# Later loading of tables, and rows of a softmax and of a norm moved from GpSimd to VectorE

### Which function is being tuned?

```python
for l in range(DEPTH):                      # DEPTH = 2
    x = x + 0.5 * swiglu_ffn(rms_norm(x, norm_ffn1[l]), ffn1_up[l], ffn1_down[l])   # d_ff = 2816
    h = rms_norm(x, norm_mix[l])
    x_pool, q_lat, kv_lat, k_rope, gate_logits = split(h @ w_in[l])
    gates = sigmoid(gate_logits + b_gate[l])
    branch_a = causal_multiscale_pool(x_pool, pool_maps[l], pool_scale[l]) @ w_pool_proj[l]
    branch_b = mla_attention(q_lat, kv_lat, k_rope, cos, sin, ...) @ w_attn_proj[l]  # 8 heads, causal
    x = x + (gates[0] * branch_a + gates[1] * branch_b) @ w_out[l]
    x = x + 0.5 * swiglu_ffn(rms_norm(x, norm_ffn2[l]), ffn2_up[l], ffn2_down[l])
return rms_norm(x, final_norm)
```

### Which lines change?

GpSimd waits for both row blocks of the first four chunks (`act_done`, 4 * TB) before it issues the tables. `last_quarter` is gone from GpSimd, and `update` on VectorE multiplies all four quarters by the gain. VectorE's `scale_first` becomes `scale`, for pairs 0, 2 and 3; GpSimd keeps pair 1. In the lists of VectorE and ScalarE some splits and copies around pairs 2 and 3 change places.

```diff
@@ -483,6 +483,7 @@
             pool.memset(neg_one[:, :], -1.0).then_inc(exponent_set, 1)
             def load_tables():
 
+                pool.wait_ge(act_done.sem, act_done.upto(0, 4 * TB))
                 pool.dma_start(rotary, c_rotary).then_inc(pos_landed, 16)
                 pool.dma_start(pos_row_i, positions[0:1, :].to_broadcast([P, S])).then_inc(pos_landed, 16)
                 with nc.allow_non_contiguous_dma(reason="256 positions"):
@@ -561,13 +562,6 @@
                 pool.tensor_tensor(both, both, rot_f.unsqueeze(1).to_broadcast([P, 2, S]),
                                    ALU.mult).then_inc(rope_done.sem, 1)
 
-            def last_quarter(L, s):
-
-                pool.wait_ge(gain_landed, (L * 3 + s) * 16)
-                pool.wait_ge(x_ready.sem, x_ready.upto(L, quarter(s, 1, 1)))
-                pool.tensor_tensor(xs[:, 1, half(1)], x[:, 1, half(1)], gain[:, half(1)],
-                                   ALU.mult).then_inc(normed_late[1].sem, 1)
-
             def next_gain(L, s):
 
                 pool.wait_ge(normed.sem, normed.upto(L, normed_count(s, TB - 1)))
@@ -583,7 +577,6 @@
                 for t in range(TB):
                     broadcast(gates[:, t, :], b_gate[bass.ds(L, 1), :], bias_landed)
                 next_gain(L, 0)
-                last_quarter(L, 1)
                 next_gain(L, 1)
                 norm_rsqrt(L, 1)
                 for i in range(2):
@@ -598,9 +591,6 @@
                 rope(L, 2)
                 normalise(L, 1)
                 rope(L, 3)
-                normalise(L, 2)
-                normalise(L, 3)
-                last_quarter(L, 2)
                 next_gain(L, 2)
                 norm_rsqrt(L, 2)
 
@@ -623,7 +613,6 @@
             for L in range(DEPTH):
                 rest(L)
                 if L < DEPTH - 1:
-                    last_quarter(L, 3)
                     norm_rsqrt(L, 3)
                 else:
                     last_rows()
@@ -869,11 +858,11 @@
                 operands(L, 3, (KN,))
                 split_mix(L, 24)
                 probs(L, 1)
+                operands(L, 3, (QRO,))
                 split_mix(L, 25)
-                operands(L, 3, (QRO,))
                 softmax(L, 2)
+                heads_out(L, 1)
                 operands(L, 3, (VV,))
-                heads_out(L, 1)
                 probs(L, 2)
                 split_mix(L, 26)
                 softmax(L, 3)
@@ -977,9 +966,8 @@
                 bank = 2 * t + h
                 mul_add(x[:, t, half(h)], psum[:, bank, :], 1.0 if s == 2 else 0.5,
                         x[:, t, half(h)]).then_inc(x_ready.sem, 1)
-                if h == 0 or t == 0:
-                    dve.wait_ge(x_ready.sem, x_ready.upto(L, quarter(s, h, t)))
-                    times(xs[:, t, half(h)], x[:, t, half(h)], gain[:, half(h)]).then_inc(normed_sem(h, t), 1)
+                dve.wait_ge(x_ready.sem, x_ready.upto(L, quarter(s, h, t)))
+                times(xs[:, t, half(h)], x[:, t, half(h)], gain[:, half(h)]).then_inc(normed_sem(h, t), 1)
 
             def normed_sem(h, t):
                 return normed_late[t].sem if h else normed.sem
@@ -1251,11 +1239,11 @@
                         src = rope_rows(p)
                     low(L, part_hi, part_count(p, part), flat(pair(p, part), 1), src, flat(pair(p, part), 0), part_lo)
 
-            def scale_first(L):
-                row, st = scores[:, 0, :], stat2[:, 0, :]
-                dve.wait_ge(exp_done.sem, exp_done.upto(L, 1))
+            def scale(L, p):
+                row, st = scores[:, p % 2, :], stat2[:, p % 2, :]
+                dve.wait_ge(exp_done.sem, exp_done.upto(L, p + 1))
                 dve.reciprocal(st[:, 12:16], st[:, 8:12]).then_inc(inv_done.sem, 1)
-                dve.wait_ge(inv_done.sem, inv_done.upto(L, 1))
+                dve.wait_ge(inv_done.sem, inv_done.upto(L, p + 1))
                 for i, cols in enumerate(ROWS):
                     last = dve.tensor_scalar(row[:, cols], row[:, cols], st[:, 12 + i:13 + i], None, ALU.mult)
                 last.then_inc(prob_done.sem, 1)
@@ -1347,7 +1335,7 @@
                 split_mix(L, 20)
                 maxima(L, 0)
                 operands(L, 1, (KN, VV, QRO))
-                scale_first(L)
+                scale(L, 0)
                 split_mix(L, 21)
                 operands(L, 2, (QN,))
                 split_mix(L, 22)
@@ -1361,14 +1349,17 @@
                 split_mix(L, 24)
                 probs(L, 1)
                 maxima(L, 2)
+                operands(L, 3, (QRO,))
+                scale(L, 2)
+                heads_out(L, 1)
+                operands(L, 3, (VV,))
                 split_mix(L, 25)
-                operands(L, 3, (QRO, VV))
-                heads_out(L, 1)
                 dve.wait_ge(gate_sig.sem, gate_sig.upto(L, 4 * TB))
                 gate_a(L, 0)
                 probs(L, 2)
                 maxima(L, 3)
                 split_mix(L, 26)
+                scale(L, 3)
                 heads_out(L, 2)
                 probs(L, 3)
                 gate_a(L, 1)
```

### What did one profiled run look like?

The page is one execution under the profiler, slowest core; times in us unless marked ns, Lnnn a source line. Parts: engine busy times, 40 slices in busy tenths (PEclk is TensorE's granted clock), DMA queues, the critical chain, the costliest instruction groups (busy, mean ns, idle before and its releaser), DMA issues.

```text
span 1124.8 us, 14588 instructions
## 1 busy us (share of the span) xinstructions
PE 1110.4 (99%) x5449; PEld 933.1 (83%) x5449; DVE 647.9 (58%) x658; ACT 535.7 (48%) x616; POOL 116.6 (10%) x110
## 2 busy tenths in 40 slices
PE   9999999999999999999999999999999999999997
PEld 6788888988988888888888888888899888888885
DVE  4555545766866554554574454566669576445454
ACT  4444443555844544444454444436477445444442
POOL 2890000200320100000020000011003101000000
PEclk9999999999999999999999999999999999999999
DMA  8868564653535566555576556538445355655641
GB/s 260 269 207 283 186 199 140 212 182 120 198 115 176 178 205 204 175 184 201 180 242 226 180 186 199 181 101 272 135 140 194 143 179 181 198 183 184 199 165 38
DMA packets 140214, 208.07 MB, mean 185 GB/s; under 512 B 5160, under 2 KB 103600, under 8 KB 139664
## 3 DMA queue, kind: packets, MB, share of 16 engines
q1 hardware_dynamic: 137616, 197.16, 53.7%
q0 software_dynamic: 2128, 9.80, 2.5%
q10 hardware_dynamic: 432, 0.59, 0.2%
HBM read 206.48 MB, written 1.05 MB: 184 GB/s over the span
## 4 chain that ended last, share of the span: by engine, by line
PE 92%; DVE 2%; ACT 2%; DMA 2%; POOL 1%; issue 1%; SPq 0%; POOLq 0%; DVEq 0%; ACTq 0%
PE psum L1408 29%; PE psum L1410 29%; PE psum L1409 29%; DMA raw<-ffn_up_dram 2%; PE psum L1499 2%; PE psum L1426 1%; DVE w_lo L952 1%; ACT w_hi L642 1%; POOL xs L568 0%; PE psum L1641 0%; DVE xT L952 0%; PE psum L1490 0%; POOL scores L555 0%; DVE x L946 0%; ACT scores L781 0%
## 5 line engine op out<-in xcount | busy, mean ns | idle before, releaser
L952 DVE TENSOR_TENSOR w_lo<-raw,w_hi 128x2048 fp32r<-128x2048 f32 (+6 forms) x208 | 431.1, 2079 | 265.2 <-ACT w_hi L642 264.9
L642 ACT ACTIVATE w_hi<-raw 128x2048 fp32r<-128x2048 f32 (+5 forms) x204 | 355.2, 1748 | 184.0 <-PE psum L1410 163.0
L1408 PE MATMUL psum<-w_hi,xT 128*128 128x512 f32 (+2 forms) x984 | 385.7, 392 | 1.2 <-DVE scores L1147 1.2
L1410 PE MATMUL psum<-w_hi,xT 128*128 128x512 f32 (+2 forms) x984 | 379.6, 386 | 0.0
L1409 PE MATMUL psum<-w_lo,xT 128*128 128x512 f32 (+2 forms) x984 | 379.0, 385 | 0.0
L1410 PEld LDWEIGHTS psum<-w_hi,xT 128*128 128x128 f32 x984 | 184.7, 188 | 36.9
L1408 PEld LDWEIGHTS psum<-w_hi,xT 128*128 128x128 f32 x984 | 184.9, 188 | 36.4 <-DVE scores L1147 1.7
L1409 PEld LDWEIGHTS psum<-w_lo,xT 128*128 128x128 f32 x984 | 185.0, 188 | 34.3 <-issue 0.2
L1408 PE MATMUL psum<-w_hi,small_T 128*128 128x512 f32 x352 | 137.7, 391 | 0.5 <-DVE small_T L952 0.5
L1410 PE MATMUL psum<-w_hi,small_T 128*128 128x512 f32 x352 | 137.1, 389 | 0.0
L1409 PE MATMUL psum<-w_lo,small_T 128*128 128x512 f32 x352 | 137.0, 389 | 0.0
(11 more groups left out here) (194 smaller groups left out, 964.9 us busy)
## 6 DMA issues: line engine op xcount, KB each, us to landing
raw<-ffn_up_dram SPq DMA_DIRECT2D x172, 512.0 KB, 4.6
raw<-ffn_down_dram SPq DMA_DIRECT2D x44, 1024.0 KB, 4.8
raw<-w_in_dram SPq DMA_DIRECT2D x20, 1024.0 KB, 5.4
raw<-w_attn_proj_dram SPq DMA_DIRECT2D x8, 1024.0 KB, 5.1
raw<-w_out_dram SPq DMA_DIRECT2D x8, 1024.0 KB, 5.1
raw<-w_uq_dram SPq DMA_DIRECT2D x8, 576.0 KB, 4.0
gates<-b_gate_dram POOLq DMA_DIRECT2D x4, 1024.0 KB, 8.7
raw<-w_ukv_dram SPq DMA_DIRECT2D x8, 512.0 KB, 3.8
```

The costliest lines, as they stand in the source:

```text
L642: last = act.activation(dst(w_hi[:, r, :]), src(raw[:, r, :]), ACT.Copy)
L952: return dve.tensor_tensor(dst, a, b, ALU.subtract)
L1408: nc.tensor.matmul(dst, a_hi, b_hi, start=first, stop=False)
L1410: return nc.tensor.matmul(dst, a_lo, b_hi, start=False, stop=last)
```

### What were the times without the change?

| | before |
|---|---|
| median of 3 runs | 1124.88 us |
| profiled execution, its own time | 1126.62 us |
| its span | 1124.8 us |
| busy: TensorE, VectorE, ScalarE, GpSimd | 1110.4, 647.9, 535.7, 116.6 us |
| chain that ended last: TensorE's share | 92% |
| TensorE's mean granted clock | 0.998 |
| 0 to 80 us: DMA of the weight queue, of GpSimd's queue | 17.31 MB, 1.81 MB |
| ScalarE's two waits for `raw` that end at 29.77 and 37.03 us | 4.62, 4.86 us |
| GpSimd: tables issued, angles and window copied | 19.08 to 23.6 us, 31.20 to 81.5 us |

### What was expected?

TensorE, busy for 1110.4 of 1124.8 us, was taken to bound the kernel; gains of 2.4 (start) + 1.6 (third pair) + 0.5 (norm) = 4.5 us gave 1120.4 us, predicted as 1120.5 us, range 1118.6 to 1123.2.

### What happened to the run time?

New time over old: 0.9956, so close to no change.

| | before | after |
|---|---|---|
| median | 1124.59 us (6 runs, 1123.84 to 1127.35) | 1120.23 us (6 runs, 1119.98 to 1120.47) |
| ratio after / before | | 0.9956, 95% interval 0.9945 to 0.9967 |
| profiled execution, its span | 1126.62, 1124.8 us | 1120.28, 1118.5 us |
| busy: TensorE, VectorE, ScalarE, GpSimd | 1110.4, 647.9, 535.7, 116.6 us | 1108.5, 653.4, 536.3, 94.0 us |

By the medians the kernel is 4.36 us faster (their quotient is 0.9961; the ratio in the table is the recorded one, with its interval). The spans differ by more, 6.3 us, because the profiled execution of before was itself 2.0 us above its median.

The account below looks back on a forecast made before the run.

Parts of the forecast that it names:

- The start: First hidden transposes: with tables issued after the fourth chunk, weights land some 5 us sooner; gain 2.4 us.
- the later load: Tables issued near 72 us: meets a weight stream with slack; angles still end near 130 us, long before the mixer.
- The strongest way to the other side: Tables stall the weight loop at 72 us, VectorE's queue holds TensorE 1 us longer per mixer: about 1128 us; slower 0.06.
- The third pair of heads: Mixer: TensorE's 1.2 us wait per layer for GpSimd's scaling goes; gain 0.6 to 1.2 per layer, 1.6 us in all.
- the give-back: Mixer, fourth pair: VectorE's longer queue may let the next transposes come only 0.6 us earlier rather than 1.2.
- The norm: Last quarter of rows: TensorE's 0.3 us wait per layer goes, then VectorE's split, 0.7 us later, is next; gain 0.5 us.

### Why was the prediction nearly exact in the sum and off in its terms?

**The main cause.** Two gains in different places. The tables no longer share the DMA engines with the first weights: with only GpSimd's wait ahead of the tables added, the kernel took 1122.58 us against 1124.4 before. And TensorE no longer stands 1.24 us in each mixer behind GpSimd's scaling of the third pair of heads: with everything changed but the tables' wait, which leaves the scaling, the order of the lists and the norm, the kernel took 1122.19 us. 1.8 and 2.2 us make 4.0 of the 4.36 measured.

**The start, forecast at 2.4 us.** The first weights were to land some 5 us sooner, and the whole loss between the hidden transposes of the first two chunks was to come back. The mechanism was right: between these transposes the profiled execution of before lost 2.36 us to the loop's step, and after it loses none (16.81 us). The two splits of ScalarE that had stood longest for weights start 3.5 and 7.8 us sooner, counted from the first of these transposes. It is the transfer that costs: with the tables loaded early and only GpSimd's arithmetic put off, the kernel took 1124.66 us and TensorE still stood 1.8 us. The tables alone give 1.8 us, not 2.4. What was mis-sized is that the loss was read from one execution, and it differs between them: these transposes are 18.73, 18.87, 19.17 and 20.77 us apart in the four traces that load the tables early, and 16.81 in all four that load them late. That the later load would meet slack held: the tables were issued at 67.5 us, the angles and the window were done at 127.9, and neither TensorE nor ScalarE waits for weights there. The strongest way to the other side, in which the tables stall the weight loop again, did not come: between 62 and 79 us the DMA share is 0.76 (0.59 before), and where it is full for some 2 us at a time (69 to 71 and 75 to 77 us) TensorE stays busy. Between 30 and 36 us of the execution after (DMA share 1.00) the engines moved 359 GB/s, at which 1.81 MB are 5.0 us. The Trainium skill, "SBUF — State Buffer", section "A bandwidth-pool intuition that's wrong (but worth ruling out)", gives about 358 GB/s between HBM and one core. This stretch agrees with it; a shorter one, from 69 to 71 us with the tables in it, shows 389 GB/s, above the page's figure.

**The third pair of heads, forecast at 0.6 to 1.2 us per mixer and 1.6 in all.** Measured in the traces: 1.04 us per mixer at the third pair (pair 2, counted from 0) and 0.03 at the fourth, 2.1 in all. The step that failed is the give-back: VectorE's longer queue was to hold the fourth pair's transposes by some 0.6 us. It did not; from the third pair's transposes to the fourth's it is 10.38 us before and 10.35 after, as VectorE ends the heads at 324.50 and TensorE comes at 324.73. The prediction also took the wait for a matter of the scaling alone. It is as much one of order: with all but two columns of GpSimd's multiply of that pair left out TensorE still waited 0.6 us for VectorE's heads, and with VectorE scaling, but behind the long split as its list had it before, the kernel took 1123.12 us, 2.9 over the changed one. Only scaling and order together bring the pair to where TensorE has nothing left to wait for but 0.2 us.

**The norm, forecast at 0.5 us in all.** TensorE was to lose its wait for GpSimd's last quarter of rows and then to wait for VectorE's split. The reason was right, the size less than half: TensorE's transposes come 0.45 us sooner, but VectorE has the multiply in its list ahead of the split and the low part, and the product starts as that low part ends. 0.12 us are left in each layer, 0.2 in all.

That the sum, 4.5 us, came nearer than its terms is luck: the start was taken 0.6 us too large against the run of the tables alone, the norm 0.3 too large, and the pairs 0.5 too small.

### What carries over to other kernels?

Where one engine is busy to 99%, list its few waits with their releasers and ask at each what would hold it next: at the norm and at the third pair another wait stood within 0.7 us of the one taken away, and the order of VectorE's list decided whether it mattered. Loads whose results are first used some 200 us later (here at 226 us) do not belong beside the first weights, even on another queue. A start that shares its DMA should be priced from several executions.

### What did the runs show of the hardware?

In the changed kernel with the third and fourth pair scaled by GpSimd again, GpSimd's multiply of 128x256 float32 at the third pair took 2.66 us, as VectorE's subtraction of two SBUF operands lay on it; in the kernel before, where none did, it took 0.61 us. The subtraction began at 313.99 us, under GpSimd's multiply of 128x512, and itself took 2.62 instead of 2.28 us. The smaller multiply ran from 314.43 to 317.09 us, and VectorE's subtraction ended at 316.61, so it got through when VectorE was done. The Trainium skill, "SBUF — State Buffer", section "Who interferes with whom", says that a VectorE instruction with two SBUF inputs contends with a GpSimd instruction that reads SBUF, and calls the pair of ports that they share an exclusive lock. This trace agrees with it.

TensorE stood 3.06 us for that multiply in each mixer. Behind this wait its granted clock fell in the first mixer from 1.00 to a mean of 0.66 between 317 and 322 us, so for the larger part of the stretch to the lower level, 1.2 GHz: products of 256 columns started 0.21 us apart instead of 0.12. That cost 1.5 us up to the next transposes (11.90 us instead of 10.35). In the second mixer, after an equal wait, the clock did not fall (10.37). The 1.24 us waits of the kernel before cost no clock. Of the six times of the kernel with GpSimd scaling three were near 1127.5 us and three from 1130.7 to 1131.9; the trace is of the first group, and the others have a lower mean granted clock (0.992 to 0.993 against 0.996), though where it fell in them was not seen.
